# Branch products of the last three branches as three rounded products of high and low parts

### Which function is being tuned?

```python
gates = jax.nn.sigmoid(gate_pre.reshape(bsz, t, N_BRANCH, D_MODEL))
w_br = p['w_branch']
merged = gates[:, :, 0] * (ys[0] @ w_br[0])
for nbr in range(1, N_BRANCH):
    merged = merged + gates[:, :, nbr] * (ys[nbr] @ w_br[nbr])
out = merged @ p['w_out']
```

### Which lines change?

For the last three branches, ScalarE rounds the branch's activations into the slot GZ and each weight block into `tabs`; VectorE subtracts both from the originals, and the low parts take the place of the originals. TensorE makes three rounded products for each of four blocks instead of one float32 product. A rounded name is given to the same memory by a second tensor of the same place. The semaphore counts of the RG-LRU are merged, the last bias `bB` and the statistics of the final norm are moved to other memory, and their load waits for the last branch.

```diff
+SPLIT_FROM = 2
+def branch_split(i, m=None):
+    l, (_, n, m_) = i // LEN, CHUNKS[i]
+    return (l * (len(BRANCH) - SPLIT_FROM) + n - SPLIT_FROM) * (KC + 1) + (m_ + 2 if m is None else m)
...
+        y_hi = H_r(GZ)
+        bw_hi = tabs_r[:, :].bitcast(F32R).rearrange("p (i q n) -> p i q n", i=2, q=CPS)
+        bw_lo = bring_r[:, :, :, :].bitcast(F32R)
...
@@ TensorE, after the gate products of chunk i
-                            y = H(BRANCH[x][1])
+                            proj, slot = mb[:, (g + 1) % 4, 0:T], BRANCH[x][1]
+                            if x >= SPLIT_FROM:
+                                pe.wait_ge(sem.branch_lo, branch_split(i))
                             for q in range(CPS):
-                                mm = pe.matmul(mb[:, (g + 1) % 4, 0:T], bring[:, j % 2, q, :], y[:, q, :],
-                                               start=(q == 0), stop=(q == CPS - 1))
+                                first, last = q == 0, q == CPS - 1
+                                if x < SPLIT_FROM:
+                                    mm = pe.matmul(proj, bring[:, j % 2, q, :], H(slot)[:, q, :], start=first, stop=last)
+                                else:
+                                    wh, wl, yh, yl = bw_hi[:, j % 2, q, :], bw_lo[:, j % 2, q, :], y_hi[:, q, :], H_r(slot)[:, q, :]
+                                    pe.matmul(proj, wh, yh, start=first, stop=False)
+                                    pe.matmul(proj, wh, yl, start=False, stop=False)
+                                    mm = pe.matmul(proj, wl, yh, start=False, stop=last)
@@ ScalarE, stream
+                        if kind == "gate" and x >= SPLIT_FROM and m == 0:
+                            act.wait_ge(sem.chunk_mm, g)
+                            act.wait_ge(*y_final(l, x))
+                            act.activation(y_hi, H(BRANCH[x][1]), ACT.Copy).then_inc(sem.branch_hi, 1)
                         split_to(i + 1)
                         at_chunk[0] = i + 1
                         if kind == "out":
                             continue
+                        if kind == "gate" and x >= SPLIT_FROM:
+                            j = GATE_N[i]
+                            act.wait_ge(bw_landed[j % 2], 16 * (j // 2 + 1))
+                            act.activation(bw_hi[:, j % 2], bring[:, j % 2], ACT.Copy).then_inc(sem.branch_hi, 1)
@@ VectorE, stream
+                        if kind == "gate" and x >= SPLIT_FROM and m == 0:
+                            y = BRANCH[x][1]
+                            dve.wait_ge(sem.branch_hi, branch_split(i, 1))
+                            dve.tensor_tensor(H_r(y), H(y), y_hi.bitcast(F32), ALU.subtract).then_inc(sem.branch_lo, 1)
                         split_to(i + 1)
                         at_chunk[0] = i + 1
+                        if kind == "gate" and x >= SPLIT_FROM:
+                            j = GATE_N[i]
+                            dve.wait_ge(sem.branch_hi, branch_split(i))
+                            dve.tensor_tensor(bw_lo[:, j % 2], bring[:, j % 2], bw_hi[:, j % 2].bitcast(F32), ALU.subtract)\
+                                .then_inc(sem.branch_lo, 1)
```

More of the change, by code:

```diff
@@ L185 @@
     ex_ok=4, pT_ok=4, se_ok=2, small_act=2, ik_copied=8, dt_ok=1, conv_act=4, sq=4, rs=4, y_ok=12,
-    lru_act=2, lru_a=1, lru_c=1, pidx_rel=2, mh_ok=4, ln_sq=4, ln_rs=1, xh_ok=16, param_cols=1, memT_ok=8,
+    lru_act=4, pidx_rel=2, mh_ok=4, ln_sq=4, ln_rs=1, xh_ok=16, param_cols=1, memT_ok=8,
     pages_ok=1, rows_copied=9, lg_ok=4, pr_ok=4, y_e=4, qr_ok=4, kv_used=16, lx_ok=2, lt_ok=2, lp_ok=2, lpt_ok=4,
@@ L189 @@
     dt_raw=1, tk_ok=18, tails_ok=4, conv_done=4, normed=4, tok_ok=2, kk_ok=2, inv_at=2, lvl_bt=12, z_ok=12, u_ok=2,
-    bt_ok=1, pt_ok=2, st_ok=2, kq_ok=2, qk_ok=2, vn_ok=16, vm_ok=8, s_new=8, mean_ok=1, yc_ok=1, lru_b=1, lru_o=1,
+    bt_ok=1, pt_ok=2, st_ok=2, kq_ok=2, qk_ok=2, vn_ok=16, vm_ok=8, s_new=8, mean_ok=1, yc_ok=1, lru_b=1, lru_o=2,
     h_rows=1, pidx_acc=2, rows_ok=1, ms_ok=4, ln_cen=4, ln_x=16, x_ok=16, rows_out=176, memv_out=16, tail_out=128,
@@ L299, in trunk, with rounded_copy_of @@
         TMP = 2112
+        def rounded_copy_of(name, shape):
+            with nc.sbuf_tensor(name, shape, F32) as same_place:
+                return same_place
         ring = sb("ring", [P, NRING, HALF, P])
         wsplit = sb("wsplit", [P, 4, 2, HALF, P])
+        bring_r = rounded_copy_of("bring_r", [P, 2, CPS, P])
         bring = sb("bring", [P, 2, CPS, P])
@@ L305, in trunk @@
         gbuf = sb("gbuf", [P, T])
+        work_r = rounded_copy_of("work_r", [P, TMP + PLACES * CPS * T])
         work = sb("work", [P, TMP + PLACES * CPS * T])
         tab = sb("tab", [P, fixed_w])
+        tabs_r = rounded_copy_of("tabs_r", [P, 1024])
         tabs = sb("tabs", [P, 1024])
@@ L342, in area, with H_r @@
             return work[:, b0:b0 + n]
+        def H_r(slot):
+            b0 = hbase + PLACE[slot] * CPS * T
+            return work_r[:, b0:b0 + CPS * T].bitcast(F32R).rearrange("p (c n) -> p c n", n=T)
+        y_hi = H_r(GZ)
+        bw_hi = tabs_r[:, :].bitcast(F32R).rearrange("p (i q n) -> p i q n", i=2, q=CPS)
+        bw_lo = bring_r[:, :, :, :].bitcast(F32R)
         tmpA = work[:, 0:CPS * T].rearrange("p (c n) -> p c n", n=T)
@@ L358, in trunk @@
         ysrow = area(DZ, 0, D)
[L359 to L362, removed]
+        gB, bB = area(LZ, 0, D), work[:, 0:D]
+        meanvar = stg[:, 0:6].rearrange("p (t k) -> p t k", t=3)
+        rstd = stg[:, 8:11]
+        stats = stg[:, 16:88].rearrange("p (t k) -> p t k", t=3)
         def hi(ap):
@@ L528, in trunk @@
             inv_at at_mm lvl_bt y_mm y_ok z_mm z_ok u_mm u_ok pt_mm pt_ok o_mm st_ok st_out kq_ok qk_mm qk_ok sk_mm
-            vn_ok vt_mm vm_ok op_mm s_new s_out lw_in lru_mm lru_act lru_a lru_b lru_c lru_o lru_out h_mm h_rows
+            vn_ok vt_mm vm_ok op_mm s_new s_out lw_in lru_mm lru_act lru_b lru_o lru_out h_mm h_rows
             lg_mm lg_ok ex_ok yc_ok hi_ok lo_ok xh_ok mh_ok ms_ok pr_ok pT_mm pT_ok ov_mm y_e qr_mm qr_ok qb_mm kv_used lt_mm lt_ok lx_ok lp_ok lpt_mm
@@ L532, in trunk @@
             ln_sum ln_cen ln_sq ln_ss ln_rs ln_x y_out se_ok mean_ok memv_out tab_id decays_in v_chain a_chain
-            cp_out cols_ok yn_ok""".split()
+            cp_out cols_ok yn_ok branch_hi branch_lo""".split()
         sem = namedtuple("Semaphores", names)(*[ctx.enter_context(nc.semaphore(n)) for n in names])
@@ L605, in _ @@
                             sp.wait_ge(sem.chunk_mm, products((l + 1) * LEN - 2 * KC - 1) + 1)
+                            sp.wait_ge(sem.sy_ok, K[l].sy_ok + 2)
                             for dst, src in ((gB, a.ln_g), (bB, a.ln_b)):
@@ L1280, in ahead, with y_final @@
                     split_to(at_chunk[0] + 1)
+                def y_final(l, n):
+                    return {2: (sem.yc_ok, K[l].yc_ok + 1), 3: (sem.lru_o, K[l].lru_o + 2), 4: (sem.sy_ok, K[l].sy_ok + 2)}[n]
                 def stream(n=1):
@@ L1480, in _ @@
                         mm = act.activation(lru(3)[:, h, :], lru(0)[:, h, :], ACT.Tanh, scale=sp4[:, h:h + 1])
-                    mm.then_inc(sem.lru_a, 1)
+                    mm.then_inc(sem.lru_act, 1)
                     ahead()
@@ L1485, in _ @@
                     act.wait_ge(sem.lru_b, base.lru_b + 1)
-                    act.activation(lru(0), lru(0), ACT.Sqrt).then_inc(sem.lru_c, 1)
+                    act.activation(lru(0), lru(0), ACT.Sqrt).then_inc(sem.lru_act, 1)
                     stream(3)
@@ L2116, in _ @@
                     ahead()
-                    dve.wait_ge(sem.lru_a, base.lru_a + 1)
+                    dve.wait_ge(sem.lru_act, base.lru_act + 3)
                     ahead()
@@ L2123, in _ @@
                     dve.scalar_tensor_tensor(lru(0), lru(3), 2.0, lru(0), ALU.mult, ALU.mult).then_inc(sem.lru_b, 1)
-                    dve.wait_ge(sem.lru_c, base.lru_c + 1)
+                    dve.wait_ge(sem.lru_act, base.lru_act + 4)
                     v(dve.tensor_tensor(lru(1), lru(1), lru(0), ALU.mult))
@@ L2135, in _ @@
                     dve.wait_ge(sem.stored, ready(l, LZ))
-                    v(dve.tensor_tensor(H(LZ), H(LZ), H(LX), ALU.mult))
+                    dve.tensor_tensor(H(LZ), H(LZ), H(LX), ALU.mult).then_inc(sem.lru_o, 1)
+                    dve.wait_ge(sem.lru_o, base.lru_o + 2)
                     dve.wait_ge(sem.h_mm, base.h_mm + 1)
```

### What did one profiled run look like?

The page is one execution under the profiler, slowest core; times in us unless marked ns, Lnnn a source line. Parts: engine busy times, 40 slices in busy tenths (PEclk is TensorE's granted clock), DMA queues, the critical chain, the costliest instruction groups (busy, mean ns, idle before and its releaser), DMA issues. The chain is left out here.

```text
span 2968.6 us, 49882 instructions
## 1 busy us (share of the span) xinstructions
PE 2796.7 (94%) x21526; PEld 2657.4 (90%) x21526; DVE 1713.5 (58%) x2615; ACT 969.6 (33%) x1296; POOL 177.9 (6%) x204
## 2 busy tenths in 40 slices
PE   8999989989999999999999999899899999999997
PEld 7998889979889898899999898899798999989997
DVE  1464576576765747344434646765767657564455
ACT  1433432223342332223224343322333423322232
POOL 0000100010000003100000110000000000031000
PEclk9999999999999999999999999999999999999998
DMA  6776544466656557666556765444666565576753
GB/s 208 199 204 185 149 127 110 120 168 160 168 146 189 144 159 214 180 176 176 156 149 186 227 176 139 108 116 129 156 179 172 153 173 142 159 212 187 206 149 116
DMA packets 832300, 487.85 MB, mean 164 GB/s; under 512 B 26133, under 2 KB 812821, under 8 KB 831603
## 3 DMA queue, kind: packets, MB, share of 16 engines
q1 hardware_dynamic: 810208, 411.98, 51.3%
q0 software_dynamic: 19840, 66.75, 7.2%
q10 hardware_dynamic: 2032, 5.93, 0.6%
HBM read 468.38 MB, written 16.47 MB: 163 GB/s over the span
## 5 line engine op out<-in xcount | busy, mean ns | idle before, releaser
L665 PE MATMUL mb<-xsplit,wsplit 128*128 128x264 f32 (+1 forms) x5312 | 1576.6, 297 | 34.9 <-DVE wsplit L1558 27.7
L666 PE MATMUL mb<-xsplit,wsplit 128*128 128x264 f32 (+1 forms) x5312 | 1524.2, 287 | 0.0
L667 PE MATMUL mb<-xsplit,wsplit 128*128 128x264 f32 (+1 forms) x5312 | 1522.7, 287 | 0.0
L665 PEld LDWEIGHTS mb<-xsplit,wsplit 128*128 128x128 f32 (+1 forms) x5312 | 1016.0, 191 | 68.8 <-issue 48.1
L666 PEld LDWEIGHTS mb<-xsplit,wsplit 128*128 128x128 f32 (+1 forms) x5312 | 1016.5, 191 | 4.4
L667 PEld LDWEIGHTS mb<-xsplit,wsplit 128*128 128x128 f32 (+1 forms) x5312 | 1010.6, 190 | 1.1
L1558 DVE TENSOR_TENSOR wsplit<-ring,wsplit 128x1024 fp32r<-128x1024 f32 (+2 forms) x664 | 777.0, 1210 | 219.1 <-ACT wsplit L1273 206.5
L1273 ACT ACTIVATE wsplit<-ring 128x1024 fp32r<-128x1024 f32 (+2 forms) x664 | 662.2, 1043 | 122.7 <-PE mb L667 92.9
L1300 ACT ACTIVATE gbuf<-mb 128x264 f32<-128x264 f32 x160 | 62.4, 390 | 858.2 <-PE mb L667 833.1
L681 PE MATMUL mb<-work,bring 128*128 128x264 f32 x1280 | 310.6, 385 | 0.0
L1588 DVE TENSOR_TENSOR gbuf<-gbuf,mb 128x264 f32<-128x264 f32 x128 | 54.9, 429 | 406.0 <-PE mb L681 403.9
(11 more groups left out here) (481 smaller groups left out, 2063.2 us busy)
## 6 DMA issues: line engine op xcount, KB each, us to landing
ring<-in_w_in_dram SPq DMA_DIRECT2D x592, 512.0 KB, 4.8
bring<-in_w_branch_dram SPq DMA_DIRECT2D x160, 256.0 KB, 3.6
ring<-in_w_out_dram SPq DMA_DIRECT2D x64, 512.0 KB, 4.6
ring<-in_w_mem_kv_dram SPq DMA_DIRECT2D x32, 512.0 KB, 3.7
work<-in_cache_mem_k_dram POOLq DMA_DIRECT2D x16, 512.0 KB, 6.2
work<-in_cache_mem_v_dram POOLq DMA_DIRECT2D x16, 512.0 KB, 5.6
work<-in_state_gdn_dram POOLq DMA_DIRECT2D x8, 512.0 KB, 5.5
out_s_gdn_dram<-work POOLq DMA_DIRECT2D x8, 512.0 KB, 4.4
```

What stands on the lines that cost most here:

```text
L665: pe.matmul(bank[0:n, 0:T], wh, ah, start=first, stop=False)
L666: pe.matmul(bank[0:n, 0:T], wh, al, start=False, stop=False)
L667: mm = pe.matmul(bank[0:n, 0:T], wl, ah, start=False, stop=last)
```

### How long did it take before?

| | |
|---|---|
| median of three runs | 2964.71 us |
| the profiled execution | 2970.36 us, span 2968.6 us |
| TensorE products, busy | 2796.7 us (94%) |
| VectorE, busy | 1713.5 us (58%) |
| ScalarE, busy | 969.6 us (33%) |
| mean granted TensorE clock | 0.971 |
| VectorE low part of streamed weights | 777.0 us in 664, 1210 ns each |
| ScalarE high part of streamed weights | 662.2 us in 664, 1043 ns each |
| branch product instructions (L681) | 1280 in 160 chunks |
| VectorE waits for branch products (L1588) | 403.9 us before 104 of 128 |

### Faster or slower?

Slower: a run takes 2.0% more time than it did.

The changed kernel took 3029.88 us (median of four runs, 3018.08 to 3033.22), the kernel before on the same chip 2963.76 us. The ratio of the two, taken over the runs, is 1.0199, interval 1.0176 to 1.0221. That is 52 to 66 us slower, 59 us by the ratio; the two medians lie 66 us apart. A small gain was forecast. The profiled span grew from 2968.6 to 3031.4 us.

A forecast was written before the change was run, and what follows sets the result against it. The prediction took TensorE to bound this stretch: about 38 us saved on branch products against 32 us of late arrivals over both layers, a small gain of about 7 us. It forecast 2957 us, range 2934 to 2982.

The forecast's parts named there:

- TensorE sets the pace and three rounded products are cheaper: TensorE, busy 94% of the span, is the limit; twelve rounded products take 1.48 us where four full-precision ones took 1.87.
- The saving counted in all 96 chunks: Branch products: 0.4 us saved in each of 96 chunks, about 38 us, wherever TensorE stays the limit.
- the first chunks of branches: The first chunk of each branch may add a little time where its slack runs out; no size given.
- The order as the important move: Branch products, formerly needing only weights from memory, now wait for VectorE to reach the chunk; VectorE then waits for them.
- 2.25 us per late arrival, 16 us per layer: Where VectorE comes late, its chain grows by 0.6 + 1.5 + about 0.15 us; 32 us for both layers.
- a rival: Waits in more chunks idle TensorE, lowering its clock: ten more us per layer, about 2978 us; chance of slower 0.27.
- Five and two late arrivals per layer: VectorE late five times per layer in the top-k search, 11 us, and twice in the sample attention, about 5 us.
- The work as a minor cost: Added per chunk: a ScalarE copy, with room there, and a VectorE subtraction of about 0.6 us; one pair per branch.

### Why was the prediction wrong?

**The main cause of the measured outcome.** The branch product of every chunk of the last three branches now waits until VectorE reaches that chunk in its own program, and TensorE has lost the lead of most of a chunk with which it used to bridge VectorE's long stretches. With this wait alone added to the old kernel, its float32 products kept and nothing split, the time rose by 61 us (ratio 1.0208), as much as with the whole change (1.0199). With all the new copies and subtractions but no wait it rose by nothing (1.0002). With the new products alone it fell by 28 us (0.9906).

**TensorE sets the pace and three rounded products are cheaper: right, size off.** The forecast was 0.4 us saved per chunk, 38 us for 96. It is 0.29 to 0.33 us in undisturbed chunks, and 28 us measured with the products alone. The 0.4 came from a stretch of 1.87 us for four float32 products at the end of which other work of TensorE followed; from one gate chunk to the next the old product adds about 1.75 us. The Trainium skill ("FP8 and Floating Point Precision", "TensorE Precision Notes") counts four passes for true float32. By it the four blocks would need 16 passes against 12, a quarter less; the trace shows less than that, 0.3 of about 1.75 us, 17%.

**The saving counted in all 96 chunks: wrong.** The forecast said that it holds "wherever TensorE stays the limit" and then took it everywhere. It held for the products alone, which lost nothing of it by VectorE's lateness, as TensorE could run ahead and the next chunk with room made it good. With the wait, the saving could no longer be carried over in the 13 chunks per layer of the stretches in which VectorE comes late, and in the others it is partly eaten by the first chunks of branches: outside the late stretches the changed kernel regained 15 us.

**The order as the important move: right.** The forecast named that TensorE would have to wait for VectorE's arrival and VectorE for the products in turn. That is what happened, in the chunks that it named and in others besides.

**2.25 us per late arrival, 16 us per layer: this step failed.** The sum was 0.6 for the subtraction, 1.5 for twelve products and 0.15 for handing over. The cost of an arrival is how much further VectorE's multiplication falls behind its place in the kernel before. In the top-k search the five arrivals cost 3.9, 3.6, 7.5, 3.3 and 4.1 us, 22.4 instead of 11. Four things were missing or too small:

- The clock. After idling 8.5 us TensorE made the twelve products 0.22 us apart instead of 0.12, so 2.8 us instead of 1.5; the granted clock from 1000 to 1010 us was 0.64. Spacings of 0.22 and 0.12 us for 264 columns are the levels of 1.2 and 2.4 GHz. VectorE waited 3.2, 2.9, 3.2 and 2.6 us for the products of the first four arrivals and 2.0 for those of the fifth, which ran at the full clock; so the clock makes about 4 of the missing 11 us. The forecast had this only as a rival, with ten us per layer for it and further waits. Over the kernel the half clock shows in the twelve products behind 14 of the 28 waits, in six of them from the first product on. The kernel before had a low clock in this search as well (0.69 from 1010 to 1020 us), behind a gap of 3.1 us in TensorE. The Trainium skill ("TensorE: Matmul & The Clock Gate", "Why this matters for your kernels") says that idle gaps between bursts of products bring the half clock back; the trace agrees, with 0.22 us spacing behind the gap of 8.5 us.
- Two rings through other work. The index products of the search's second half stand behind the delayed branch product in TensorE's program. ScalarE needs them, and VectorE needs ScalarE: at 1020.78 it idles 3.5 us where it had no idle time before. That is the 7.5 us arrival. Behind the fourth arrival VectorE waits 1.7 us for attention products of TensorE (at 1049.11), where it had no idle time before either; that is in the 4.1 us. The two make about 5 of the missing 11 us.
- The round trip at the full clock. VectorE waited 2.0 us for twelve products where 1.5 + 0.15 was set down: the first two start 0.2 us apart, and the last one's own length comes on top of the starts.
- The subtraction takes 0.68 us, not 0.6. With the round trip this makes the remaining 2 us.

**Five and two late arrivals per layer: too few.** In the choice of the rows to gather, another 10.0 us per layer were lost in five chunks, a stretch that the forecast left out; before the change VectorE's idle time in front of its multiplications there lay between nothing and 4.4 us (0.7, 4.4, none, 2.1 and 0.9). The start of the sample attention cost 6.3 us in three chunks instead of 5 in two. Together it was 38.7 us per layer, not 16. Outside these stretches the first chunks of branches cost 0.6 to 1.1 us each, which the forecast had named without a number.

**The work as a minor cost: right where nothing waits for it, not where something does.** Alone it costs nothing. Behind the wait it does: the change lost 77.4 us in the three stretches of both layers, the old kernel with nothing but the wait added 62.7 (20.3 + 7.1 + 4.7 and 20.3 + 5.6 + 4.7). The difference, about 15 us, is as much as the cheaper products gave back elsewhere, which is why the change and the bare wait end at nearly the same time. That this difference is the work's is worked out, not run by itself: 26 subtractions of 0.68 us would make 18 us, but the clock also fell further with the change (mean 0.961 against 0.969 with the wait alone), and that is in the difference too.

**Splitting earlier.** With the same work, but the branch weights split together with the streamed weights of the next chunk, the excess fell from 1.99% to 0.53%. The loss in the top-k search went from 22.4 to 5.6 us per layer; in the other two stretches it stayed near 13 us of 16, by the look of the programs because they prepare little ahead there. Whether preparing ahead in those as well would turn the change into a gain was not tried.

### What carries over to other kernels?

Before an operand of the limiting engine is made by another engine, ask where in that engine's program the making stands, not how long it takes: here 66 us of added work were free and a wait of one memset cost 61 us. Count every chunk in which the other engine comes with no or little idle time before it, price each at the whole round trip, the lowered clock and whatever hangs on the delayed instruction included, and take the saving only from the chunks that are left. Work of this kind belongs with what is already prepared ahead, and every long stretch of the helper engine needs such a place.

### What did the runs show that was not expected?

The 8.5 us gap was followed by products at the low clock from the first one. A gap of 2.0 us was followed by the low clock too: the twelve products from 1013.66 began 0.12 us apart and, from the fourth on, ran 0.22 us apart. The same came behind the gap at this place in layer two (2.1 us), while a gap of 1.8 us at 1175.20 was followed by eleven intervals of 0.12 us or so. The fall can come a few products after the gap, so the products right behind a gap don't tell whether it will be paid for:

```profile
1013.86 0.28 PE L712 MATMUL mb<-work_r,tabs_r 128*128 128x264 f32 x1
1013.98 0.33 PE L713 MATMUL mb<-work_r,bring_r 128*128 128x264 f32 x1
1014.11 0.42 PE L711 MATMUL mb<-work_r,tabs_r 128*128 128x264 f32 x1
1014.33 0.42 PE L712 MATMUL mb<-work_r,tabs_r 128*128 128x264 f32 x1
```
